# A decoder layer with a 32-expert MoE: slots of 2 MB, router on unscaled rows, float32 gather, earlier norms, alternating output tiles

## The diff under test

The ring has 9 slots of 2 MB instead of 18 of 1 MB; a gate-up tile holds two adjacent rows for each partition (16 KB in one piece), a down tile four. The router's matmuls take residual rows as they are, `norm_ffn_w` is multiplied into `w_router`, and the row's 1/rms is applied to the logits. Half of the rows' columns are turned while the last output tile runs. The gather takes float32 rows (`u2`, scaled by 1/rms) in place of three bf16 parts, and `norm_ffn_w` is applied when the gathered tokens are moved, by VectorE instead of ScalarE. The cross and memory norms run earlier than their transposes, and the tiles of the two `w_co` blocks alternate. In the cross-attention, ScalarE's exponential reads PSUM directly, without VectorE's copy ahead of it. The memory is loaded ahead of the gate's bias, the bias table is split without waiting for a load of `norm_ffn_w`, and the masks come from a broadcast comparison and a reduction.

```diff
-RING = 18
+RING = 9
...
+ORDER_OF_TILES = [(n, i) for n, b in enumerate(BLOCKS) for i in range(b[5])]
+_co = len(BLOCKS) - 2
+ORDER_OF_TILES[-4:] = [(_co, 0), (_co + 1, 0), (_co, 1), (_co + 1, 1)]
...
+    put(LAST_TILE["gate", (0, 0)], "mem_norm", 0)
     put(LAST_TILE["gate", (0, 1)], "mem", 0)
     put(LAST_TILE["ck", 0] - 1, "merged", 0)
+    put(LAST_TILE["o", 1], "cross_norm", 0)
     put(LAST_TILE["cv", 0], "cross_in", 0)
     for i in range(len(CROSS_STEPS)):
         put(LAST_TILE["cq", 1] - 1 + i, "cross", i)
+    put(LAST_TILE["co", 0], "turn_half", 0)
     put(LAST_TILE["co", 1], "router", 0)
...
-GU_TILES, DN_TILES = KD, KD // 2
+GU_TILES, DN_TILES = KD // 2, KD // 4
...
-        w_gu = A["w_gu"][0].rearrange("e (k p) n -> e p k n", p=P)
+        w_gu = A["w_gu"][0].rearrange("e (t p k) n -> e t p (k n)", p=P, k=2)
         w_dn = A["w_dn"][0].rearrange("e (h p j) n -> e h p (j n)", h=2, p=P)
...
             def load_gu(slot, expert, k):
 
-                sp.dma_start(ring[slot][:, :], w_gu[expert, :, k, :]).then_inc(S(f"ring{slot}_loaded"), 16)
+                sp.dma_start(ring[slot][:, :], w_gu[expert, k, :, :]).then_inc(S(f"ring{slot}_loaded"), 16)
 
             def load_dn(slot, expert, q):
 
-                cols = slice(2 * D * (q % 2), 2 * D * (q % 2) + 2 * D)
-                sp.dma_start(ring[slot][:, :], w_dn[expert, q // 2, :, cols]).then_inc(S(f"ring{slot}_loaded"), 16)
-
-            first_early = LAST_TILE["o", 1]
-            t = 0
-            for kind, _, w, row, col, tiles in BLOCKS:
-                for i in range(tiles):
-                    dst = raw[t % RAW]
-                    if t >= RAW:
-                        sp.wait_ge(S("lo_done"), t - RAW + 1)
-                    loaded = S(f"raw{t % RAW}_loaded")
-                    if kind == "kvdt":
-                        r = TK * P * i
-                        sp.dma_start(dst[:, :, 0:2 * KVD], w_slice(w, r, C_K, 2 * KVD)).then_inc(loaded, 16)
-                        sp.dma_start(dst[:, :, 2 * KVD:2 * KVD + SH], w_slice(w, r, C_DT, SH)).then_inc(loaded, 16)
-                    else:
-                        sp.dma_start(dst[:, :, :], w_slice(w, row + TK * P * i, col)).then_inc(loaded, 16)
-                    if first_early <= t < first_early + EARLY:
-                        if t == first_early:
-                            sp.wait_ge(S("merged_hi"), KD // 2)
-                        load_gu(t - first_early, 0, t - first_early)
-                    t += 1
+                sp.dma_start(ring[slot][:, :], w_dn[expert, q, :, :]).then_inc(S(f"ring{slot}_loaded"), 16)
...
+                if t == LAST_TILE["o", 1]:
+                    wait_read(sp, "gate", (1, 1))
+                    load_gu(0, 0, 0)
+                if t == LAST_TILE["cv", 0]:
+                    sp.wait_ge(S("merged_hi"), KD // 2)
+                    sp.wait_ge(S("mem_hi"), KD // 2)
+                    load_gu(1, 0, 1)
...
-            sp.wait_ge(S("hn_hi"), KD // 2)
+            sp.wait_ge(S("pe_tiles"), LAST_TILE["cq", 1] + 1)
             load_tile(2)
             sp.wait_ge(S("pe_tiles"), LAST_TILE["cv", 1] + 1)
             load_tile(3)
             sp.wait_ge(S("cprobs_made"), CH)
             load_tile(4)
+            sp.wait_ge(S("pe_tiles"), TD - 2)
+            load_tile(6)
+            sp.wait_ge(S("lo_done"), TD)
             load_tile(5)
-            sp.wait_ge(S("cross_hi"), CH)
-            load_tile(6)
-            sp.wait_ge(S("lo_done"), TD - 1)
+            sp.wait_ge(S("pe_tiles"), TD - 1)
             load_tile(7)
-            sp.wait_ge(S("lo_done"), TD)
+            sp.wait_ge(S("pe_tiles"), TD)
             load_tile(8)
-            for m in range(9, 15):
-                sp.wait_ge(S("pe_tiles"), TD - 2 + (m - 9) // 2)
-                load_tile(m)
-            sp.wait_ge(S("bias_split"), 5)
-            load_tile(15)
-            sp.wait_ge(S("logits_made"), 1)
-            load_tile(16)
-            sp.wait_ge(S("parts_made"), 1)
-            load_tile(17)
             sp.dma_start(fw[:, :], A["final_norm_w"].to_broadcast([P, D])).then_inc(S("fw_loaded"), 16)
...
                 elif what == "router":
+                    pe.wait_ge(S("wr_scaled"), 1)
+                    pe.wait_ge(S("counters_made"), 2)
+                    wait_moved("turn_half")
                     for c in range(NT):
+                        cs = slice(c * P, (c + 1) * P)
+                        pe.wait_ge(S("h_rows"), c + 1)
+                        use.claim(4 + c)
+                        for j in range(TK):
+                            res = tr(bank[4 + c][:, j * P:(j + 1) * P], h[:, c, TN + j * P:TN + (j + 1) * P], ident[:, :])
+                        res.then_inc(S(f"bank{4 + c}_full"), 1)
+                        use.next(4 + c)
+                        use.claim(6 + c)
+                        for k in range(TK):
+                            mm(bank[6 + c][:, 0:NE], u2t[:, k, cs], w_r[:, k, :], start=k == 0, stop=False,
+                               skip_group_check=True)
+                    for c in range(NT):
+                        cs = slice(c * P, (c + 1) * P)
+                        pe.wait_ge(S(f"bank{4 + c}_free"), use.n[4 + c])
+                        for k in range(TK, KD):
+                            res = mm(bank[6 + c][:, 0:NE], u2t[:, k, cs], w_r[:, k, :], start=False, stop=k == KD - 1,
+                                     skip_group_check=True)
+                        res.then_inc(S(f"bank{6 + c}_full"), 1)
+                        use.next(6 + c)
...
+            def turn_half():
+                wait_read(pe, "co", 0)
+                for b in (4, 5):
+                    use.claim(b)
+                    for k in range(2):
+                        for c in range(NT):
+                            f = (2 * (b - 4) + k) * P
+                            res = tr(bank[b][:, k * T + c * P:k * T + (c + 1) * P], h[:, c, f:f + P], ident[:, :])
+                    res.then_inc(S(f"bank{b}_full"), 1)
+                    use.next(b)
+                moved["turn_half"] = [(4, use.n[4]), (5, use.n[5])]
...
+                for kk in range(2):
+                    for b in range(2):
+                        for n in range(2):
+                            at = 2 * D * kk + D * b + TN * n
+                            res = mm(bank[b][SLOTS * n:SLOTS * n + SLOTS, :], xe[:, 2 * k + kk, :], w[:, at:at + TN],
+                                     start=False, stop=k == GU_TILES - 1 and kk == 1, skip_group_check=True)
...
+                if first:
+                    pe.wait_ge(S("rows_scaled"), NT)
                 for k in range(KD):
-                    for j in range(3):
-                        for c in range(NT):
-                            res = mm(bank[4][:, k * SLOTS:(k + 1) * SLOTS], xp[j][:, c, k * P:(k + 1) * P],
-                                     sel[:, c, :], start=k == 0 and j == 0 and c == 0,
-                                     stop=j == 2 and c == 1, skip_group_check=True)
+                    rows_of = slice(2 * P * (k // 2) + k % 2, 2 * P * (k // 2) + 2 * P, 2)
+                    for c in range(NT):
+                        res = mm(bank[4][:, k * SLOTS:(k + 1) * SLOTS], u2[:, c, rows_of], sel[:, c, :],
+                                 start=k == 0 and c == 0, stop=c == 1, skip_group_check=True)
                 res.then_inc(S("gathered"), 1)
...
-            pe.wait_ge(S("moe_ready"), 1)
-            end = pe.value_load(last_pass[0:1, 0:1], min_val=PASSES[0], max_val=PASSES[-1])
             pe.wait_ge(S("bias_split"), 5)
             gate_up_bias(1, True)
+            count_tokens()
             gather(1, True)
...
+                elif what == "turn_half":
+                    A_(stat[:, 58:59], ident[:, 0:1], ACT.Sqrt)
+                    wait_read(act, "co", 0)
+                    for c in range(NT):
+                        A_(u2[:, c, 0:TN], h[:, c, 0:TN], ACT.Square, accum_out=stat[:, 40 + c:41 + c])
+                    spread(0)
+                    for b in (4, 5):
+                        use.full(b)
+                        A_(u2t[:, 2 * (b - 4):2 * (b - 4) + 2, :], bank[b][:, :].rearrange("p (k t) -> p k t", k=2),
+                           ACT.Copy).then_inc(S(f"bank{b}_free"), 1)
+                        use.next(b)
+                    scale_rows(0)
                 elif what == "router":
+                    use.full(4)
+                    A_(u2t[:, TK:KD, 0:P], bank[4][:, :].rearrange("p (k t) -> p k t", k=TK), ACT.Copy
+                       ).then_inc(S("bank4_free"), 1)
+                    spread(1, True)
+                    scale_rows(1)
...
+            def spread(c, copy_too=False):
+                act.wait_ge(S("h_rows"), c + 1)
+                A_(u2[:, c, TN:D], h[:, c, TN:D], ACT.Square, accum_out=stat[:, 42 + c:43 + c]).then_inc(S("ffn_ms"), 1)
+                if copy_too:
+                    act.wait_ge(S("bank5_full"), use.n[5] + 1)
```

(167 more changed lines are left out.)

252 lines of the change are left out of this document (82 added, 170 removed).

## The program it belongs to

```python
h = h + merged @ w_out
h = h + cross_attention(rmsnorm(h, norm_cross_w), rmsnorm(mem, norm_mem_w), w_cq, w_ckv, w_co)
t = rmsnorm(h, norm_ffn_w)                        # (256, 1024) float32
logits = t @ w_router + b_router                  # (256, 32)
top_v, top_i = top_k(logits, 4); top_w = softmax(top_v)
gate = sum(one_hot(top_i) * top_w)                # (256, 32)
for e in range(32):
    gu = t @ w_gu[e] + b_gu[e]                    # w_gu[e] (1024, 2048): 8 MB
    g, up = split(gu); g = min(g, 7); up = clip(up, -7, 7)
    act = (up + 1) * (g * sigmoid(1.702 * g))
    y += gate[:, e:e+1] * (act @ w_dn[e] + b_dn[e])   # w_dn[e] (1024, 1024): 4 MB
out = rmsnorm(h + y, final_norm_w)
```

## Baseline

| | before |
|---|---|
| median of 3 runs | 1561.07 us |
| the profiled execution: its own time | 1559.09 us |
| its span in the profile | 1557.3 us |
| TensorE matmul busy | 1378.8 us (89%) |
| VectorE, ScalarE busy | 543.7 us (35%), 394.6 us (25%) |
| TensorE mean granted clock | 0.961 |
| DMA rate in nearly every slice of 39 us from about 620 us on | 421 to 423 GB/s |
| expert loads: 256 of w_gu, 128 of w_dn | 1024 KB each, 26.5 us from issue to landing |

### One profiled run, no edit

How to read it: one execution, slowest core, us unless ns; L and a number is a source line. 1 busy time by engine, 2 the same in 40 slices (tenths; PEclk the granted TensorE clock), 3 DMA queues, 4 the chain that set the end, 5 groups by cost and what they waited for, 6 DMA issues and landing times.

```text
span 1557.3 us, 21312 instructions
## 1 busy us (share of the span) xinstructions
PE 1378.8 (89%) x8276; PEld 768.5 (49%) x8276; DVE 543.7 (35%) x994; ACT 394.6 (25%) x581; POOL 61.8 (4%) x114
## 2 busy tenths in 40 slices
PE   6788888989798985999999989989989989998995
PEld 6777876867687874343434333323323333333331
DVE  5577566666564445121212112112111111211212
ACT  4466556445445323010101010001001001000101
POOL 1000000000010030000000000000000000000000
PEclk9899999999899995999999999999999999999998
DMA  6322323335474475999999999999999999999995
GB/s 201 106 83 81 109 82 109 109 135 190 161 241 146 147 281 206 399 421 421 421 423 422 422 422 422 422 422 422 422 422 422 422 421 422 422 422 422 422 422 208
DMA packets 93245, 477.90 MB, mean 307 GB/s; under 512 B 8752, under 2 KB 9904, under 8 KB 43920
## 3 DMA queue, kind: packets, MB, share of 16 engines
q1 hardware_dynamic: 92208, 473.74, 75.9%
q0 software_dynamic: 992, 3.54, 0.7%
HBM read 476.20 MB, written 1.05 MB: 306 GB/s over the span
## 4 chain that ended last, share of the span: by engine, by line
PE 36%; DMA 21%; SPq 19%; DVE 3%; issue 3%; ACT 2%; POOL 0%; DVEq 0%; POOLq 0%; ACTq 0%
PE bank L488 14%; PE bank L758 11%; DMA ring<-in_w_gu 10%; DMA ring<-in_w_dn 10%; SPq L378 10%; SPq L383 9%; PE bank L768 4%; PE bank L829 2%; PE bank L780 1%; PE bank L501 1%; DVE w_lo L1207 1%; PE bank L595 1%; PE bank L809 1%; PE bank L668 0%; PE bank L791 0%
## 5 line engine op out<-in xcount | busy, mean ns | idle before, releaser
L758 PE MATMUL bank<-ring,xe 128*64 128x512 f32 x2048 | 453.5, 597 | 7.8 <-DMA ring<-in_w_gu 7.1
L758 PEld LDWEIGHTS bank<-ring,xe 128*64 128x64 f32 x2048 | 142.4, 137 | 313.7 <-issue 273.6
L768 PE MATMUL bank<-ring,ae 128*64 128x512 f32 x1024 | 241.6, 601 | 50.1 <-DMA ring<-in_w_dn 50.1
L1715 DVE TENSOR_TENSOR h<-bank,h 128x512 f32<-128x512 f32 x128 | 82.5, 686 | 353.0 <-PE bank L829 353.0
L1207 DVE TENSOR_TENSOR w_lo<-raw,w_hi 128x2048 fp32r<-128x2048 f32 (+1 forms) x66 | 152.1, 2308 | 100.6 <-ACT w_hi L884 100.4
L768 PEld LDWEIGHTS bank<-ring,ae 128*64 128x64 f32 x1024 | 67.2, 136 | 223.0 <-issue 126.4
L488 PE MATMUL bank<-xta,w_hi 128*128 128x256 f32 x912 | 174.1, 293 | 2.2 <-DVE xta L1237 2.2
L1703 DVE TENSOR_SCALAR gg<-bank 128x512 f32<-128x512 f32 x32 | 22.1, 692 | 392.4 <-PE bank L758 392.4
L488 PEld LDWEIGHTS bank<-xta,w_hi 128*128 128x128 f32 x912 | 148.5, 199 | 3.3 <-issue 2.6
L1139 ACT ACTIVATE gs<-gg 128x512 f32<-128x512 f32 x32 | 20.2, 630 | 468.6 <-DVE gg L1703 468.6
L884 ACT ACTIVATE w_hi<-raw 128x2048 fp32r<-128x2048 f32 (+1 forms) x66 | 124.3, 1886 | 51.2 <-PE bank L488 18.4
(11 more groups left out here) (283 smaller groups left out, 1312.1 us busy)
## 6 DMA issues: line engine op xcount, KB each, us to landing
ring<-in_w_gu SPq DMA_DIRECT2D x256, 1024.0 KB, 26.5
ring<-in_w_dn SPq DMA_DIRECT2D x128, 1024.0 KB, 26.5
raw<-in_w_in SPq DMA_DIRECT2D x24, 1024.0 KB, 5.0
raw<-in_w_ssm_o SPq DMA_DIRECT2D x8, 1024.0 KB, 5.3
raw<-in_w_gate SPq DMA_DIRECT2D x8, 1024.0 KB, 5.1
raw<-in_w_ckv SPq DMA_DIRECT2D x8, 1024.0 KB, 5.1
raw<-in_w_attn_o SPq DMA_DIRECT2D x4, 1024.0 KB, 5.0
raw<-in_w_out SPq DMA_DIRECT2D x4, 1024.0 KB, 5.6
```

The lines of the kernel that those rows point to most:

```text
L758: res = mm(bank[b][SLOTS * n:SLOTS * n + SLOTS, :], xe[:, k, :], w[:, cols], start=False, stop=k == GU_TILES - 1, skip_group_check=True)
L768: res = mm(bank[2][SLOTS * n:SLOTS * n + SLOTS, :], ae[:, 2 * q + kk, :], ring[m % RING][:, cols], start=False, stop=q == DN_TILES - 1 and ...
L1715: res = V.tensor_tensor(h[:, c, cols], bank[6 + n][:, :], h[:, c, cols], ALU.add)
```

## Forecast, written ahead of the run

TensorE's dependency chain was taken to bound the kernel up to the first expert tile, the weight stream after it. Net 20 + 16 - 4 = 32 us, so 1561 - 32 = 1529 us, with 1514 to 1546 holding it 8 times in 10.

## On the chip

Faster: a run takes 2.8% less time than it did.

The changed kernel takes 1517.73 us (median of four executions: 1513.88, 1517.66, 1517.80, 1517.89) against 1560.96 us of the kernel before on the same chip: a ratio of 0.9722, 95% interval 0.971 to 0.9734, or 43.2 us less. The profiled execution took 1513.88 us, its span is 1512.0 us; it is the shortest of the four, 4 us under the other three.

A forecast was written before the change was run, and what follows sets the result against it.

The forecast's parts named there:

- 20 us from the dense part: Before the expert loop: memory and cross norms now run under matmuls, 18 us, plus 2 us for a dropped copy.
- 16 us from the router: Last eviction to first expert tile, 33 us: scaling, three parts and half the transposes leave the chain, 17 us remain.
- 4 us given back in the loop: Expert loop: first refill waits for a 2 MB tile, about 2 us, and coarser last tiles cost 2 us.
- the half clock after it: Dense part: transposes at half speed after TensorE's norm waits of 8.4 and 6.4 us; 18 us counted with clock kept up.
- a copy left out of the cross-attention: Dense part, cross-attention: dropping this copy was to save 2 us.
- what stays: From last eviction to first expert tile: 17 us estimated for the rest of the 33 us chain.
- Cutting the rows into three bf16 parts: Router chain before the first expert tile: this work leaves it, among the edits that together gain 16 us.
- bytes and rate stay as they are: Expert loop's weight stream: 12 MB an expert at 422 GB/s, 29.8 us, left unchanged; the end moves with the first refill.
- The gather in the loop: Expert loop: float32 gather of 32 records takes TensorE 3.5 us against 1.57 us, making 28.1 us an expert.
- Its main case for a slower kernel: Loop gather: strided weight reads take twice that, 7 us, 31.6 us an expert, 1610 us in all; slower given 0.08.
- 28.9 us an expert: Expert loop: limit above which TensorE, starting with a full ring, would end after the stream.

## Afterwards

### Why the prediction was right, and where its sum was off

The forecast was 1529 us, as 20 us from the dense part, plus 16 us from the router, less 4 us given back in the loop. Measured were 1517.73 us, 43.2 us under the kernel before. The direction holds, and so do the two large terms in size, one of them partly by luck; the third term, the loop, had the wrong sign. In the two profiled executions, which the stretches below are read from, the difference is 45.3 us.

**The main cause of the gain** is that the expert loop starts 35.9 us earlier: its first tile is at 582.97 us instead of 618.86 us. Of these, 32.8 us are idle time of TensorE that is gone from the chain of dependent steps ahead of the loop (102.1 us before, 69.3 us after). An earlier start reaches the end: with the norms put back alone, the first expert tile came 14.7 us later and the span was 16.5 us longer. The other 9.4 us are from the loop, where a higher rate of the weight stream more than pays for what was given back.

**Dense part, forecast 20 us: measured 18.5.** The reason given was the idle time ahead of the transposes of the memory and cross norms and the half clock after it, priced at 18 us, and 2 us for a copy left out of the cross-attention. With the norms put back alone the kernel took 15 us more (ratio to the kernel before 0.9819 against 0.9722), two holes of 9.4 and 6.4 us came back in TensorE's work, and the last eviction (the addition of the last output tile into `h`) moved from 567.35 to 582.08 us. So the norms are worth 14.7 us, less than the 18 us in the sum. The other 3.8 us are from the remaining edits; that the copy is worth 2 us is not shown. With the output tiles in the old order the first expert tile came 1.2 us later and the total was about 4 us more, at the edge of what the intervals tell apart.

**Router, forecast 16 us: measured 17.4.** The forecast took 33 us from the last eviction to the first expert tile, and estimated 17 us for what stays; 15.6 us stayed. By the two timelines the gain has three parts. From the last eviction to the last logits it was 605.45 - 585.86 = 19.6 us and is 572.30 - 567.35 = 4.9 us: ahead of the transposes stood the norm of whole rows, which matmuls on unscaled rows don't need, half of the transposes now run earlier, and the 32 records of the router's matmuls take 0.98 + 0.98 + 1.95 = 3.9 us instead of 7.00 us. From the logits to the first gather it was 9.9 us and is 2.8 us: here the shorter way to the masks and the earlier selection of tokens count, which the forecast didn't name. And from the start of that gather to the first expert tile it was 3.5 us and is 7.9 us, as the float32 gather takes 7.09 us there instead of 2.78 us; the forecast priced this gather for the loop alone. So 14.6 + 7.1 - 4.4 make up the 17.4 us, and that the term came out right is in part luck, as two things that it left out go against each other. No run undid the router's edits by themselves. Cutting the rows into three bf16 parts, which the forecast had in that chain, ended on VectorE at 605.38 us, just when the router's matmuls were done too, so how much leaving it out gave is open.

**Loop, forecast 4 us longer: measured 9.4 us shorter. This is the step that failed**, at the words that bytes and rate stay as they are. The bytes do; the rate rose from 422 to 428 GB/s, because a partition's part of a load is now 16 KB in one piece. With pieces of 8 KB and the same 2 MB loads the rate was 421 GB/s and the kernel took 1526.73 us. With two loads of 8 KB pieces for each slot it was 421 GB/s and 1528.42 us. With pieces of 8 KB in 2 MB loads the loop takes 931.7 us, 4.3 us more than the 927.4 us before. That agrees with the 4 us forecast for the coarser first refill and last tiles, but the two weren't taken apart, and 421 in place of 422 GB/s over 402.7 MB would alone be about 2 us (an estimate from these rates). So the piece is worth about 14 us of loop by the profiles, 10 to 12 us by the ratios (0.9788 and 0.9796 against 0.9722), and without it the time would have been close to the 1529 us that were forecast. The Trainium skill, DMA: Bandwidth & Descriptors, section "Where 436 GB/s comes from", gives 435.2 GB/s as the ceiling of the ports into the on-chip memory. The trace agrees in that no slice of the loop is above 430 GB/s. The same page's section "Measured (HBM→SBUF, 128 partitions, SWDGE, issued from GpSimd)" goes by the size of the transfer, and has 425 GB/s at 16 MB. No run here has loads of 16 MB; in this case, with loads issued by SyncE, 2 MB loads gave 421 or 428 GB/s, by the piece.

**The gather in the loop.** The forecast had 3.5 us for it and 28.1 us for an expert. Its main case for a slower kernel was that reading every second column as weights doubles this, to 7 us and 1610 us in all. The gather takes 3.98 us, and the cadence is 28.59 us. With adjacent columns it took 3.79 us, so the stride costs 0.2 us. The forecast also said that up to 28.9 us an expert TensorE, starting with a full ring, would end no later than a stream at 422 GB/s. The limit itself was not tried, but the 28.6 us that came are under it, and with pieces of 8 KB in two loads, at 421 GB/s, TensorE waited for weights from 1198.5 us on. At 428 GB/s the two now end nearly together, and TensorE never waits for weights in the changed kernel. Leaving out half of each later gather, 1.9 us an expert, gave 1514.99 us, less than 3 us under the changed kernel with overlapping intervals, since TensorE then waited for weights, at 29.4 us an expert. So a faster TensorE alone would win 1 to 3 us; a faster stream alone was not tried, and finds no wait of TensorE that it could remove.

### What to carry to other kernels

When a stream sets the pace of a long loop, look at three things one by one: when it starts, its bytes, and its rate. A change in how tiles lie in memory may change the rate too. Here a rate higher by a percent and a half, over 402.7 MB, was worth 10 to 14 us, not far from the 17 us of a page of edits in the router. Read, too, how much head start the full ring gives the stream: TensorE may be quicker than the stream at each expert and still not wait, and what counts is who ends last. And when a step moves out of a chain, look at every piece of that chain in the profile after: an item that got slower can hide behind one that got faster.

### What the runs showed of the hardware that was not expected

- The rate of 2 MB loads into 128 partitions was 428 GB/s with 16 KB in one piece for each partition and 421 GB/s with two pieces of 8 KB, with a DMA share of 1.01 in both. When the stream set the pace, an expert took 29.39 us with the first (half of the later gathers left out) and 29.86 us with the second; each of the 16 DMA engines moves 48 pieces of 16 KB in that time, so one piece more for each 16 KB costs an engine about 10 ns. This is an estimate, and its mechanism is open.
- Loads of 1 MB for one half of the partitions each, in pieces of 16 KB, moved 215 GB/s, half of the rate, at the same DMA share of 1.01; the kernel took 2424.87 us. The Trainium skill, DMA: Bandwidth & Descriptors, section "Rules for kernel authors", advises one transfer to 128 partitions, as two to separate halves use the same engines and serialize. The run agrees that the split gains nothing; the halved rate is what it showed beyond that, and its mechanism wasn't tried.
- While TensorE waited between tiles in that run, its granted clock was 0.80 over 200 us, between the low and the high of its two levels (1.2 and 2.4 GHz), and 16 matmul records on a weight tile took 5.0 to 6.4 us right after waits for loads of 3.3 to 6.1 us, and 3.65 us in others of the same stretch.
- In the router, after short dependent matmuls with gaps, the clock was 0.66 over 570 to 590 us, and the first gather of the changed kernel took 7.09 us, a later one 3.98 us.
